# Squares, normalisation and weight splits of the attention pairs moved from GpSimd to ScalarE and VectorE

**Profiler page.** One profiled execution on the slowest core, in us unless ns is written; L12 is line 12 of the kernel. 1 busy time (PEld: TensorE's weight loads), 2 busy tenths in 40 slices (PEclk: granted clock), 3 DMA queues, 4 the chain that ended last, 5 costly groups with the idle time before them and its releaser, 6 DMA issues.

```text
span 1521.5 us, 21048 instructions
## 1 busy us (share of the span) xinstructions
PE 1313.4 (86%) x7148; PEld 1131.1 (74%) x7148; DVE 995.7 (65%) x1293; ACT 826.0 (54%) x1030; POOL 456.0 (30%) x426
## 2 busy tenths in 40 slices
PE   4889898988989898799926999999999999999970
PEld 4878897877878787678825887787777777777860
DVE  3356667365474724533376888888888888788855
ACT  4357576344352424511124777777777777777740
POOL 2410142244353421011001334433344434342420
PEclk9989999999999998999957999999999999999995
DMA  6210101020201102030143999999999999999948
GB/s 175 71 42 1 42 1 42 1 56 1 56 18 42 32 1 112 2 138 28 42 179 128 352 369 352 362 366 353 361 366 370 345 373 366 352 357 348 390 152 336
DMA packets 88020, 284.54 MB, mean 187 GB/s; under 512 B 14741, under 2 KB 39573, under 8 KB 70045
## 3 DMA queue, kind: packets, MB, share of 16 engines
q1 hardware_dynamic: 76588, 262.82, 47.4%
q0 software_dynamic: 10224, 16.80, 3.1%
q10 hardware_dynamic: 1152, 4.19, 0.7%
HBM read 277.46 MB, written 26.77 MB: 200 GB/s over the span
## 4 chain that ended last, share of the span: by engine, by line
PE 52%; DMA 15%; DVE 13%; issue 10%; ACT 8%; POOL 1%; SPq 0%; DVEq 0%; POOLq 0%; ACTq 0%
PE psum L575 40%; DMA arena<-in_expert_w_gate_dram 13%; PE psum L697 5%; ACT unit_hi_w L1108 4%; DVE xT_lo L1617 2%; PE psum L666 2%; PE psum L679 2%; DVE unit_lo_w L1528 2%; PE psum L564 1%; DVE arena L1277 1%; ACT arena L960 1%; PE psum L787 1%; DVE arena L1347 1%; DVE arena L1677 1%; ACT w_hi_r L907 1%
## 5 line engine op out<-in xcount | busy, mean ns | idle before, releaser
L1528 DVE TENSOR_TENSOR unit_lo_w<-arena,unit_hi_w 128x2048 fp32r<-128x2048 f32 x210 | 478.2, 2288 | 110.0 <-ACT unit_hi_w L1108 109.4
L1108 ACT CAST unit_hi_w<-arena 128x2048 fp32r<-128x2048 f32 x210 | 401.5, 1914 | 149.1 <-DMA arena<-in_expert_w_down_dram 76.5
L575 PE MATMUL psum<-unit_hi_w,xT_hi 128*128 128x512 f32 x560 | 223.9, 400 | 33.0 <-DVE xT_lo L1617 30.5
L575 PE MATMUL psum<-unit_hi_w,xT_lo 128*128 128x512 f32 x560 | 220.0, 393 | 0.0
L575 PE MATMUL psum<-unit_lo_w,xT_hi 128*128 128x512 f32 x560 | 219.8, 392 | 0.0
L575 PE MATMUL psum<-w_hi_r,aT_hi 128*128 128x384 f32 x512 | 179.5, 351 | 17.5 <-DVE w_lo_r L399 10.1
L575 PE MATMUL psum<-w_lo_r,aT_hi 128*128 128x384 f32 x512 | 173.3, 338 | 0.0
L575 PE MATMUL psum<-w_hi_r,aT_lo 128*128 128x384 f32 x512 | 173.2, 338 | 0.0
L1824 POOL DMA_INDIRECT arena<-f_rows,tok_col x36 | 75.0, 2085 | 306.9 <-issue 280.1
L697 PE MATMUL psum<-arena 128*128 128x128 f32 x816 | 121.6, 297 | 39.0 <-ACT arena L953 32.5
L1277 DVE CUSTOM_DVE_ANT_0 arena<-psum,arena 128x640 f32<-128x640 f32 (+7 forms) x96 | 66.9, 721 | 132.4 <-PE psum L666 127.4
(11 more groups left out here) (207 smaller groups left out, 2338.7 us busy)
## 6 DMA issues: line engine op xcount, KB each, us to landing
arena<-in_expert_w_gate_dram SPq DMA_DIRECT2D x70, 1024.0 KB, 6.9
arena<-in_expert_w_up_dram SPq DMA_DIRECT2D x70, 1024.0 KB, 6.8
arena<-in_expert_w_down_dram SPq DMA_DIRECT2D x70, 1024.0 KB, 7.4
arena<-in_w_in_dram SPq DMA_DIRECT2D x17, 512.0 KB, 5.2
arena<-y_rows SPq DMA_DIRECT2D x8, 1024.0 KB, 10.2
arena<-in_x_dram SPq DMA_DIRECT2D x8, 512.0 KB, 6.5
w_out_in<-in_w_out_dram SPq DMA_DIRECT2D x1, 4096.0 KB, 12.8
arena<-in_x_dram SPq DMA_DIRECT2D x2, 2048.0 KB, 10.5
```

Of the source, the lines that this page charges most:

```text
L575: last = pe.matmul(out, lhs, rhs, start=start and n == 0, stop=stop and n == 3 * len(pairs) - 1)
L1108: act.copy(unit_hi_w[u][:, :, :], unit_in[u]).then_inc(unit_hi, 1)
L1528: dve.tensor_tensor(unit_lo_w[u][:, :, :], unit_in[u], unit_hi_w[u][:, :, :].bitcast(F32), ALU.subtract) \
```

**Starting point.**

- median of 3 runs: 1525.18 us (1521.23 to 1530.14)
- profiled execution: 1523.24 us, span 1521.5 us
- TensorE busy: 1313.4 us (86%)
- VectorE busy: 995.7 us (65%)
- ScalarE busy: 826.0 us (54%)
- GpSimd busy: 456.0 us (30%)

**Task.**

```python
qd = rmsnorm(qd.reshape(b, s_len, DIFF_HEADS, 2, HEAD_DIM), diff_qk_norm[0]).transpose(0, 2, 3, 1, 4)
kd = rmsnorm(kd.reshape(b, s_len, DIFF_HEADS, 2, HEAD_DIM), diff_qk_norm[1]).transpose(0, 2, 3, 1, 4)
...
qc = rmsnorm(qc, ca_qk_norm[0])
kc = rmsnorm(kc, ca_qk_norm[1])
...
def rmsnorm(x, gain):
    x32 = x.astype(jnp.float32)
    y = x32 * lax.rsqrt(jnp.mean(x32 * x32, axis=-1, keepdims=True) + EPS)
    return (y * gain.astype(jnp.float32)).astype(x.dtype)
```

**Patch.** ScalarE computes the square of each projected query/key tile of jobs 2 to 7 from PSUM, between its copy of the tile and its copy of the values. VectorE does the multiplies that normalise (one step later than GpSimd did) and, in the differential pairs, the subtractions that split the weights. GpSimd keeps the power function (and the masks of the stick-breaking pairs).

```diff
--- before.py
+++ after.py
@@ -910,6 +910,11 @@
                 bank = 7 if job else 4 + t % 4
                 act.wait_ge(pj_ready, job * T + (t + 1))
                 act.copy(qk[:, t, :], psum[:, bank, 0:2 * P])
+                if job >= SB_JOBS:
+                    i = job - SB_JOBS
+                    if i * T + t >= 2:
+                        act.wait_ge(qk_summed, i * T + (t - 1))
+                    act.activation(squares[:, t % 2, :], psum[:, bank, 0:2 * P], ACT.Square).then_inc(qk_sq, 1)
                 act.copy(v_of[job % 2][:, t, :], psum[:, bank, 2 * P:QKV3]).then_inc(pj_act, 1)
 
             def late(j, s):
@@ -1258,6 +1263,21 @@
                         dve.tensor_scalar(qk_ms[:, :, half * T:(half + 1) * T], qk_ss[:, :, half * T:(half + 1) * T],
                                           1.0 / HEAD, EPS, ALU.mult, ALU.add).then_inc(qk_ms_ready, 1)
 
+            def normed_half(j, s):
+
+                i = j + 1 - SB_JOBS
+                for half in [t // 4 for t in summed_at(j, s - 1) if t % 4 == 3]:
+                    dve.wait_ge(qk_rstd_ready, 2 * i + (half + 1))
+                    ts = slice(half * T // 2, (half + 1) * T // 2)
+                    for n in range(2):
+                        for h in range(2):
+                            c0 = n * P + h * HEAD
+                            r = qk_rstd[:, n, half * T + h:(half + 1) * T:2]
+                            last = dve.tensor_tensor(qk[:, ts, c0:c0 + HEAD], qk[:, ts, c0:c0 + HEAD],
+                                                     bass.AP(r.tensor, r.offset, [*[list(d) for d in r.ap], [0, HEAD]]),
+                                                     ALU.mult)
+                    last.then_inc(qk_normed, 1)
+
             def next_qk(a, p):
                 if a.first + p + 1 < LAST_JOB:
                     low_qk(*PAIRS[a.first + p + 1])
@@ -1320,6 +1340,7 @@
                     if s < SB.units:
                         sb_softplus(p, s)
                     mean_squares(j, s)
+                    normed_half(j, s)
                     if j == 0 and s in (2, 3):
                         for n in ((0, 1) if s == 2 else (2,)):
                             low_w(dve, 1, n)
@@ -1388,6 +1409,10 @@
                     if s == T + 1:
                         next_qk(DF, p)
                     mean_squares(DF.first + p, s)
+                    normed_half(DF.first + p, s)
+                    if s in (7, 8):
+                        for n in ((0,) if s == 7 else (1, 2)):
+                            low_w(dve, DF.first + p + 2, n)
                     if 3 <= s < T + 3:
                         df_square(p, s - 3)
                     if s >= 5:
@@ -1423,6 +1448,7 @@
                     if s == CA.units + 1:
                         next_qk(CA, p)
                     mean_squares(CA.first + p, s)
+                    normed_half(CA.first + p, s)
                     if 5 <= s < 5 + KD and p == CA.pairs - 1:
 
                         k = s - 5
@@ -1715,16 +1741,7 @@
                                pattern=[[1, P]], channel_multiplier=-1).then_inc(s_pool_const, 1)
 
 
-            def square_tiles(j, s):
-
-                i = j + 1 - SB_JOBS
-                for t in squared_at(j, s):
-                    pool.wait_ge(pj_act, (j + 1) * T + (t + 1))
-                    if i * T + t >= 2:
-                        pool.wait_ge(qk_summed, i * T + (t - 1))
-                    pool.tensor_tensor(squares[:, t % 2, :], qk[:, t, :], qk[:, t, :], ALU.mult).then_inc(qk_sq, 1)
-
-            def normed_half(j, s):
+            def root_half(j, s):
 
                 i = j + 1 - SB_JOBS
                 for half in [t // 4 for t in summed_at(j, s) if t % 4 == 3]:
@@ -1733,16 +1750,6 @@
                     pool.tensor_tensor(qk_rstd[:, :, cs], qk_ms[:, :, cs],
                                        mhalf[:, 0:2 * T].rearrange("p (a b) -> p a b", a=2),
                                        ALU.pow).then_inc(qk_rstd_ready, 1)
-                    pool.wait_ge(qk_rstd_ready, 2 * i + (half + 1))
-                    ts = slice(half * T // 2, (half + 1) * T // 2)
-                    for n in range(2):
-                        for h in range(2):
-                            c0 = n * P + h * HEAD
-                            r = qk_rstd[:, n, half * T + h:(half + 1) * T:2]
-                            last = pool.tensor_tensor(qk[:, ts, c0:c0 + HEAD], qk[:, ts, c0:c0 + HEAD],
-                                                      bass.AP(r.tensor, r.offset, [*[list(d) for d in r.ap], [0, HEAD]]),
-                                                      ALU.mult)
-                    last.then_inc(qk_normed, 1)
 
             def keep_earlier(buf, t, wait, done, value):
 
@@ -1758,8 +1765,7 @@
                         keep_earlier(2 + s % 2, s // 2, SBS["sp_ready"], SBS["sp_masked"], p * SB.units + (s + 1))
                     if s >= 1:
                         keep_earlier((s - 1) % 2, (s - 1) // 2, SBS["w_exp"], SBS["p_ready"], p * SB.units + s)
-                    square_tiles(j, s)
-                    normed_half(j, s)
+                    root_half(j, s)
 
             for p in range(SB.pairs):
                 sb_pair(p)
@@ -1767,22 +1773,17 @@
             def df_pair(p):
                 j = DF.first + p
                 for s in range(T + 4):
-                    square_tiles(j, s)
                     if 3 <= s < T + 3:
                         t = s - 3
                         pool.wait_ge(DFS["yd_ms_ready"], p * T + (t + 1))
                         pool.tensor_tensor(yd_rstd[:, t % 4:t % 4 + 1], yd_ms[:, t % 4:t % 4 + 1], mhalf[:, 0:1],
                                            ALU.pow).then_inc(DFS["yd_rstd_ready"], 1)
-                    normed_half(j, s)
-                    if s in (7, 8):
-                        for n in ((0, 1) if s == 7 else (2,)):
-                            low_w(pool, j + 2, n)
+                    root_half(j, s)
 
             for p in range(DF.pairs):
                 df_pair(p)
             for s in range(CA.units):
-                square_tiles(CA.first, s)
-                normed_half(CA.first, s)
+                root_half(CA.first, s)
 
 
             pool.wait_ge(CAS["o_read"], 1 + CA.pairs * CA.results)
```

**Outcome.** The changed kernel took 1532.56 us (median of 20 runs, 1526.0 to 1536.58), the kernel before 1524.71 us (20 runs). The profiled execution of the changed kernel is its fastest (1526.0 us, span 1524.2), so its trace may show the change at its mildest.

The account below looks back on a forecast made before the run. TensorE was taken to set the pace in most of the attention pairs, so its waits count. Terms of 6 + 5.6 - 1 + 0.5 = 11 us lost, partly absorbed by slack, became 7 us lost: 1532 us, range 1521 to 1542.

Parts of the forecast that it names:

- the hand-over of the one PSUM bank: While the next job is projected, a square between ScalarE's two reads lengthens 18 waits by 0.3 to 0.4 us: about 6 us lost.
- the second group of multiplies on VectorE: Last tiles of a differential pair, no projection left, TensorE waits for VectorE: about 1.4 us in four pairs, 5.6 us lost.
- The first group: First four normalising multiplies of a job on VectorE: fall where projections cover them, so no loss was counted.
- The price of a group: Four multiplies of 128x256 on VectorE, estimated at 1.2 to 1.7 us from a reduce and a subtract.
- The splits: End of differential pairs: three splits cost VectorE 3.7 us, 3.4 us come back; nothing to 2 us gained over four pairs.
- the mix and the small square: VectorE operations at differential pair ends, 2.66 and 2.43 us during GpSimd's splitting; estimated to lose about 1.3 and 2.1 us.
- The sum: All terms over the attention pairs: 6 + 5.6 - 1 + 0.5 = 11 us lost at full weight, forecast as 7 us lost.
- The forecast's rival: New VectorE and ScalarE work lands in idle time, stretched operations shrink in four pairs: 1517 us; faster by over 0.5%: 0.18.

**Why the prediction came out in time and missed in one step.**

The forecast was 1532 us, 7 us lost; measured were 1532.56 us and 6.9 us lost.

**The main cause in the changed kernel's trace is the hand-over of the one PSUM bank.** TensorE projects tile after tile into one bank and may start only once ScalarE has read the last tile out; the change puts a square between ScalarE's two reads. A differential pair's way from its first to its fifth projection grew from 20.2 to 21.4 us; of the 5.7 us by which the last transposes of the attention came later, 4.0 lie in these stretches of the four pairs, 0.7 in the ends of the pairs (fifth projection to the next pair's first) and 0.9 in the end of the first chunked pair. With the squares alone moved, the kernel lost 5.6 us (ratio 1.0037, 1.0020 to 1.0054). With squares and splits moved, it took 1532.2 us with the squares between the reads and 1527.2 us with them behind: 5.0 us for their place (the ratios, 1.0052 and 1.0008, are 6.7 us apart). With the multiplies on VectorE as well, the same shift of the squares gave nothing back (1533.7 us, ratio 1.0068): the loss is gone only when the squares lie behind the reads and the multiplies are on GpSimd. Forecast were 6 us, from 18 hand-overs at 0.3 to 0.4 us; it was about 0.3 us each, as ScalarE overlaps neighbouring instructions (0.28 us from start to start of a 0.39 us square). The mechanism was right and the size a little high.

**The step that failed: that the second group of multiplies on VectorE, 1.4 us in each of four pairs, adds 5.6 us to the loss.** The first group, held to be covered by projections, was: the four stretches are 85.7 us with the multiplies and 85.4 without. The price of a group was right too (1.43 us), and the traces with and without the multiplies differ by 4.3 us at the four pair ends and by 0.9 us in the first chunked pair. But the medians show none of it in the changed kernel: undone, it took 1532.2 us (ratio 1.0052) against 1532.6 us (1.0045). By an estimate from the two intervals, the multiplies were worth there something between 4 us gained and 2 us lost; 5.6 us lost lies outside. Where the squares do not lengthen the hand-over, they cost more than forecast: moved alone, 9.1 us (1.0060, 1.0038 to 1.0081); on top of splits and squares behind the reads, the ratio went from 1.0008 to 1.0068, which is 9.2 us. So the terms do not add. Two pieces of this are seen. The first is the order of work: VectorE takes its instructions in order, and its wait for GpSimd's power lies ahead of a read that TensorE needs; the earlier the squares, the shorter the wait of TensorE (1.58 us in the changed kernel, 1.97 us with ScalarE's squares behind the reads, 2.15 us with GpSimd's squares ahead of the power). The second is the clock. Behind the waits of 1.97 and 2.15 us the same ten matmuls took 1.93 and 1.69 us, at a granted clock of 0.91 from 580 to 600 us; behind the 1.58 us they took 1.38, at 1.00. With the multiplies on VectorE and the squares behind the reads, a pair end ran at 0.83 where the changed kernel's had 1.00, and the two slowest of this kernel's eight runs (1542.1 and 1542.4 us) had the lowest mean clock, 0.939. Over all timed executions the mean granted clock was 0.951 in the changed kernel and 0.952 with the squares alone moved, but 0.947 with the multiplies undone, between 0.944 and 0.946 in the other four kernels of the experiments, and 0.948 to 0.949 in the kernel before. So the kernel with the multiplies undone had shorter pair ends and was granted a lower clock on the mean. The clock was only seen, not varied; why a longer hand-over hides the cost of the multiplies stays open.

**The splits** were put at nothing to 2 us gained, since the mix and the small square would shrink by 1.3 and 2.1 us in each pair and three splits of 1.22 us come in. They shrank so (the mix from 2.53 to 1.29 us on the mean), the splits took 1.22 us each, and moved alone they changed nothing clear of the noise (1525.1 against 1525.4 us, ratio 0.9998, 0.9982 to 1.0014). In the traces the pair ends became 1.7 us shorter with the splits alone moved, and 3.9 us shorter, which is more than forecast, (186.8 to 182.9) where the squares were on ScalarE already; of that the times show nothing (1531.3 and 1532.2 us). That VectorE was held up by GpSimd is shown by this: alone with the splits moved, the mix is back at 1.29 us. The Trainium skill, SBUF — State Buffer, section "SBUF: two separate sides", says that a VectorE operation with two SBUF inputs and a GpSimd operation that reads SBUF exclude each other, the later one waiting for the whole of the other. For the splits the trace agrees: in the kernel before, the small square, begun at 453.08 us and 0.29 us long by itself, ended at 455.5 us, when GpSimd's second split ended at 455.4:

```profile
449.70 5.67 POOL L399 TENSOR_TENSOR w_lo_r<-arena,w_hi_r 128x1024 fp32r<-128x1024 f32 x2
```

For GpSimd's power function the measurement differs from that rule: a mix with two SBUF inputs, begun while the power ran, took no longer than usual (1.02 us; the last section has the rows).

**The sum** of the terms was 11 us, cut to 7 for slack that no row showed. That the 7 fits is luck: the term that gave way was the multiplies', and the cut was not argued from it. The forecast's rival, a kernel 8 us faster because VectorE is free of GpSimd, named a real gain (the mix and the small square did shrink), but the splits on VectorE and the longer hand-over use it up.

**What to carry to other kernels.**

Where one buffer passes between two engines, price new work by whether it lies before or behind the signal that hands the buffer back: 0.3 us before it cost about 5 us over the kernel, the same work behind it about nothing (1.0008), as long as nothing else was added to the pair ends. Terms read one by one from a trace need not add: here the multiplies moved alone cost at least as much as all three parts together. A wait for a slow engine, put into an in-order queue, also holds up whatever stands behind it: look for the first thing behind it that the pacing engine needs.

**What the runs showed of the hardware.**

GpSimd's power of 16 numbers per partition took 2.91 us and did not hold VectorE up: a mix of 768 elements with both inputs in SBUF, begun 0.5 us into it, took 1.02 us, in line with 0.89 us for 640 and 1.15 us for 896. Start and length in the changed kernel:

```profile
374.49 2.91 POOL L1750 TENSOR_TENSOR qk_rstd<-qk_ms,mhalf 128x16 f32<-128x16 f32 x1
...
374.99 1.02 DVE L1368 SCALAR_TENSOR_TENSOR arena<-arena,mix 128x768 f32<-128x768 f32 x1
```

A split on GpSimd stretched a mix of 1024 elements from 1.28 to 2.66 us. So how long GpSimd is busy does not say how long VectorE is shut out.

The same work behind the attention lasted between 925 and 941 us in eight profiled executions, more than the change is worth; a difference of a few microseconds had to be read from medians, or from milestones ahead of that part.
